# Five pairs' attention probabilities turned by VectorE and a DMA round trip, in a layer step on eight cores

## The chip, the cores and the metric

The kernel runs on the 8 cores of one Trainium2 chip. Each core has a TensorE (PE in the profile), a VectorE (DVE), a ScalarE (ACT), a GpSimd (POOL) and a SyncE (SP), and 16 DMA engines between its SBUF and the device's memory. All cores run the same program on their own inputs. The time is that of the device for one execution, in microseconds, and the slowest core sets it. TensorE's granted clock is given as a share of 2.4 GHz; its other level is 1.2 GHz, 0.5 in the profile.

## The reference

One layer of a streaming encoder: 1024 prompt frames and 64 sample frames with a past of 256, width 1024. A normalised input is projected once; branch A is attention with forget gates (16 heads of 64), branch B is retention (4 heads), both are gated, summed and projected, and an MLP follows. Cut to the attention of the prompt, the scores of a block of 128 queries are masked, normalised and multiplied with the values:

```python
s = jnp.einsum('bqhd,bkhd->bhqk', qi, k) * scale
s = s + (ci[..., :, None] - c_t[:, :, None, :])
s = jnp.where(kpos[None, :] <= qpos[:, None], s, -jnp.inf)
p = jax.nn.softmax(s, axis=-1)
return jnp.einsum('bhqk,bkhd->bqhd', p, v)
```

In the retention part the change concerns one product of the sample frames: the queries, with their decay, times the old state, `jnp.einsum('bnhk,hn,bhkv->bnhv', qf, q_dec, state)`.

## The kernel before

Each core owns 128 prompt frames and 8 sample frames as queries and sees all 1024 + 64 frames as keys. Its own frames come last in the core's order of keys, so the causal triangle lies in the last 128 columns of the scores. A product that must be exact to f32 is made of two f32r parts, a rounded one by ScalarE ("hi") and the rest by VectorE ("lo"), and takes three matmuls. Weights come in 512 KB tiles through a ring of five slots, later eleven, that SyncE loads in the order of the list `UNITS` (line 474). A slot is loaded again when the engine that read it last has counted up its semaphore `spent`. Everything is ordered by hand: each engine has one program, and semaphores join them.

Retention (up to about 290 us). For head i, TensorE runs `scores(i)`, `sample_scores(i)`, `keys(i + 1, 1)` (the second half of the next head's keys, 72 matmuls), `gates(i)` and `keys(i + 2, 0)`; the loop stands in lines 1539 to 1549. At i = 2, `old_state()` (line 1527, its matmuls are line 1536) stands between the key tile and the gates: 32 small matmuls on four tiles of the state, which sit in four of the ring's slots. The gate tiles that follow them in `UNITS` use those slots. The results go to two shared PSUM banks in turn; `shared_bank` (line 1418) makes TensorE wait until VectorE has emptied the use before the last. VectorE weighs the scores (line 1042), multiplies keys with cosine and sine (line 990), and GpSimd subtracts and adds these products to the rotated keys (lines 528 and 530). ScalarE loads two blocks of input rows for the next part (line 718) when the key tiles are through.

Attention (about 370 to 595 us). The 16 heads go in 8 pairs p, a stage each. TensorE's stage is, in order: `fox_scores(p)`, 8 matmuls of 512 columns into PSUM banks 3 to 6 with two mask matmuls between them (line 1689); `fox_keys(p + 1)`, 72 matmuls into banks 0 to 2; `turn_probs(p)`, sixteen 128x128 transposes of the scaled probabilities into banks 3 to 6 (line 1697); the entries of `ENTRIES[p + 1]`, which are value tiles of 24 matmuls, a query, and in stages 1, 3 and 5 a sample tile, in banks 0 to 2 in turn; and `probs_values(p)`, 16 matmuls (line 1708). In stages 6 and 7 gate tiles (`own`) stand in place of keys or entries.

Meanwhile VectorE takes the maximum of each row (line 1268), ScalarE the exponential with its sum (line 832), VectorE scales by the reciprocal (lines 1272 and 1274). After the transposes ScalarE rounds the turned probabilities from PSUM (line 856) and VectorE subtracts (line 1286). Between these stand the keys' parts (lines 793 and 1222), the rounding of the next key weights (lines 627 and 922) and the entries' parts (lines 777 and 1201), in the order that each engine's program gives. GpSimd copies the keys of a pair across (line 603) and stores them (line 606), and stores values (line 590).

Of the kernel before, what the change touches and what calls it, by code (L numbers as in the profile page):

```python
# [19 lines left out]
F32 = mybir.dt.float32  # L20
# [23 lines left out]
QUARTER = 32  # L44
HF, DF = 16, 64
PAIRS = HF // 2
HR, DK, DV = 4, 256, 512
# [135 lines left out]
def shared(use):  # L183
    return 7 - use % 2
# [36 lines left out]
def memory(nc):  # L221
# [74 lines left out]
    place("probs1", [P, TILES, 2, P], F32R)  # L296
    at[0] = base
    place("e", [P, 2, SEQ]); place("probs0", [P, TILES, 2, P], F32R)
# [46 lines left out]
def build(nc, ins, outs):  # L345
# [21 lines left out]
    rt_moved, rt_squared, tables_scaled = sem("rt_moved"), sem("rt_squared"), sem("tables_scaled")  # L367
# [3 lines left out]
    v_s_zeroed = sem("v_s_zeroed")  # L371
# [27 lines left out]
                                                 sem("e_scaled"))  # L399
    p_moved, p_rounded, p_split, pv_done, o_low, o_high = (sem("p_moved"), sem("p_rounded"), sem("p_split"),  # L400
                                                           sem("pv_done"), sem("o_low"), sem("o_high"))
    ps_copied, merged_step, gated = sem("ps_copied"), sem("merged_step"), sem("gated")
# [4 lines left out]
    o_inverse, o_kept, o_turned = sem("o_inverse"), sem("o_kept"), sem("o_turned")  # L407
# [50 lines left out]
    probs = lambda a: mem["probs1" if a else "probs0"]  # L458
    LAST_Y = U_VS[HR - 1][NV - 1]
# [52 lines left out]
    def _(pool):  # L512
# [73 lines left out]
        nc.gpsimd.memset(mem["v_s"][DEC:P, :], 0.0).then_inc(v_s_zeroed, 1)  # L586

        def values_out(g):
            pool.wait_ge(v_kept, g + 1)
            pool.dma_start(outs["v"][:, g * VW:(g + 1) * VW], mem["v_own"][:, 0:VW]).then_inc(v_out, 16)  # L590
        values_out(0)
        pool.wait_ge(logf_ready, 1)
        pool.dma_start(outs["logf"], mem["low"][:, OWN0:OWN0 + M]).then_inc(logf_out, 16)
        for p in range(PAIRS):
            pool.wait_ge(kf_rounded, 2 * NS * (p + 1))
            if p == 0:
                pool.wait_ge(v_s_zeroed, 1)
            for a in range(2):
                if 2 * p + a:
                    pool.wait_ge(k_doubled, 2 * p + a)  # L600
                else:
                    pool.wait_ge(fox_zeroed, 4)
                nc.gpsimd.tensor_copy(mem["k_st"][half(a), a, 0, :], mem["k_st"][half(a), a, 1, :].bitcast(F32))\  # L603
                    .then_inc(k_doubled, 1)
            pool.wait_ge(k_kept, 2 * p + 2)
            pool.dma_start(outs["k"][p], mem["k_own"][:]).then_inc(k_out, 16)
            if p in (2, 4, 6):
                values_out(p // 2)
        pool.dma_start(outs["ks"], mem["k_s"][:]).then_inc(k_out, 16)
# [6 lines left out]
    def _(act):  # L616
# [228 lines left out]
        for p in range(PAIRS):  # L845
            for a in range(2):
                exp(p, a)
            if p + 1 < PAIRS:
                keys_hi(p + 1)
            else:  # L850
                for o in range(GA_FIRST, DC):
                    gate_copy(o)
            for n in range(4):
                a, t0 = n // 2, 4 * (n % 2)
                act.wait_ge(p_moved, 4 * p + (4 if a else n + 1))
                nc.scalar.activation(probs(a)[:, t0:t0 + 4, 0, :], bank(3 + n).rearrange("p (t n) -> p t n", n=P), ACT.Copy)\
# [29 lines left out]
        act.wait_ge(o_turned, 1)  # L886
# [29 lines left out]
    def _(dve):  # L916
# [86 lines left out]
        dve.wait_ge(rt_squared, 1)  # L1003
        nc.vector.tensor_tensor(mem["kd_cols"][:, 0:TILES], mem["kd_cols"][:, 0:TILES], mem["rt2"][:, 0:TILES], ALU.mult)\
            .then_inc(bank_free, 1)
        dve.wait_ge(rt_squared, 2)
        own_rt2 = mem["rt2"][0:DEC, TILES:TILES + 1]
        nc.vector.tensor_tensor(mem["kd_cols"][0:DEC, TILES:TILES + 1], mem["kd_cols"][0:DEC, TILES:TILES + 1], own_rt2, ALU.mult)\
            .then_inc(bank_free, 1)
        nc.vector.tensor_scalar(mem["tab_s"][:], mem["tab_s"][:], own_rt2, None, ALU.mult).then_inc(tables_scaled, 1)  # L1010
# [47 lines left out]
        dve.wait_ge(tables_scaled, 1)  # L1058
# [217 lines left out]
        for p in range(PAIRS):  # L1276
            for a in range(2):
                row_max(2 * p + a, bank(3 + 2 * a, SEQ))
            for a in range(2):
                row_scale(2 * p + a, mem["e"][:, a, :])  # L1280
            if p + 1 < PAIRS:
                keys_lo(p + 1)
            for n in range(4):
                dve.wait_ge(p_rounded, 4 * p + n + 1)
                a, t0 = n // 2, 4 * (n % 2)
                nc.vector.tensor_tensor(probs(a)[:, t0:t0 + 4, 1, :], bank(3 + n).rearrange("p (t n) -> p t n", n=P),
                                        probs(a)[:, t0:t0 + 4, 0, :].bitcast(F32), ALU.subtract).then_inc(p_split, 1)
            if p + 2 < PAIRS:
                rest(SPLIT.index(U_K[p + 2]))
                for g, t in ENTRIES[p + 1]:  # L1290
# [16 lines left out]
        dve.wait_ge(p_moved, 4 * PAIRS + 1)  # L1307
# [4 lines left out]
        nc.vector.tensor_copy(mem["o_s"][:], bank(0, VW)).then_inc(o_kept, 1)  # L1312
        dve.wait_ge(o_turned, 1)
# [67 lines left out]
    def _(pe):  # L1381
# [289 lines left out]
        def fox_scores(p):  # L1671
# [29 lines left out]
        def probs_values(p):  # L1701
            pe.wait_ge(p_split, 4 * p + 4)
# [24 lines left out]
        for p in range(PAIRS):  # L1727
# [6 lines left out]
            turn_probs(p)  # L1734
# [13 lines left out]
        pe.wait_ge(p_split, 4 * PAIRS)  # L1748
# [27 lines left out]
        pe.wait_ge(v_s_zeroed, 1)  # L1776
# [12 lines left out]
        pe.wait_ge(o_kept, 1)  # L1789
        for odd in range(2):  # L1790
            last = nc.tensor.transpose(bank(1, P, odd * P), mem["o_s"][:, odd * P:(odd + 1) * P], mem["ident"][:])
        last.then_inc(o_turned, 1)
# [95 lines left out]
def program(nc, shapes):  # L1888
# [3 lines left out]
    build(nc, ins, {n: nc.dram_tensor(f"out_{n}", s, F32, kind="ExternalOutput").ap() for n, s in outs.items()})  # L1892
# [70 lines left out]
```

## Time and profile before

| | |
|---|---|
| three timed runs, median (lowest to highest) | 765.49 us (765.48 to 766.66) |
| profiled execution | 766.03 us; span of its slowest core, core 3: 764.2 us |
| spans of the other cores | 757.1 to 763.1 us |
| busy on core 3: TensorE | 746.7 us, 98% (weight loads 735.1 us) |
| VectorE, ScalarE, GpSimd | 331.1 us, 206.0 us, 86.1 us |
| chain that ended last | TensorE 93%, DMA 3%, VectorE 2%, ScalarE 1% |
| DMA | 118.05 MB, mean 154 GB/s |

Span and busy times are from the page of the profile, which describes one execution on the slowest core. "Busy" of TensorE counts pipelined matmuls and so overlaps; the chain of waits tells what the end hung on. In the rows, "x16" is a count of instructions, and what stands behind "<-" is what released a wait.

### The profile page before, as it was taken

The numbers are of one execution on the slowest core, as the hardware profiler recorded it, in microseconds if no ns is written. First come the engines' busy times: TensorE is split into PE (matmuls) and PEld (weight loads), VectorE is DVE, ScalarE is ACT, GpSimd is POOL, SyncE is SP. The second block draws the span as 40 slices with busy tenths as digits, with TensorE's granted clock in tenths as the row PEclk, the third lists the DMA queues.
The fourth block names the chain that finished last, engine by engine and source line by source line (L and its number), as shares of the span: only waits on it lengthen the run. The fifth ranks groups of instructions, "written<-read, shape, count | busy, mean of one in ns | idle before, by whom it ended". The sixth has DMA issues, their size and how long they took to land.

```text
span 764.2 us, 13317 instructions; the slowest of 8 cores (757.1 to 764.2 us)
## 1 busy us (share of the span) xinstructions
PE 746.7 (98%) x5669; PEld 735.1 (96%) x5669; DVE 331.1 (43%) x698; ACT 206.0 (27%) x412; POOL 86.1 (11%) x101
## 2 busy tenths in 40 slices
PE   8999999969999999999999999999999999999996
PEld 7899999969999999999999999999999999999996
DVE  4855414123678463243464555544444234332011
ACT  4831101003333113213244434333343301111000
POOL 0344323220000004001011001010120000000000
PEclk9999999989999999999999999999999999999998
DMA  8871424265220685175012111210346888888860
GB/s 242 284 249 56 126 96 141 81 199 170 66 90 15 212 282 152 57 268 172 32 59 66 56 60 34 89 59 1 127 139 250 284 300 269 289 282 285 287 222 30
DMA packets 33434, 118.05 MB, mean 154 GB/s; under 512 B 4296, under 2 KB 4872, under 8 KB 33376
## 3 DMA queue, kind: packets, MB, share of 16 engines
q1 hardware_dynamic: 30384, 109.01, 43.0%
q0 software_dynamic: 2272, 6.26, 2.4%
q10 hardware_dynamic: 720, 1.95, 1.0%
q8 instruction: 45, 0.74, 0.4%
q14 instruction: 13, 0.11, 0.0%
HBM read 114.76 MB, written 2.43 MB: 153 GB/s over the span
## 4 chain that ended last, share of the span: by engine, by line
PE 93%; DMA 3%; DVE 2%; ACT 1%; SPq 1%; issue 0%; DVEq 0%
PE psum L1395 40%; PE psum L1412 22%; PE psum L1640 12%; PE psum L1563 7%; PE psum L1708 2%; PE psum L1513 2%; PE psum L1697 2%; DMA x<-in_x_t 2%; DMA ring<-in_w_ret 1%; DVE rs L939 1%; PE psum L1690 1%; PE psum L1646 1%; PE psum L1687 1%; PE psum L1809 0%; ACT sq L640 0%
## 5 line engine op out<-in xcount | busy, mean ns | idle before, releaser
L1412 PE MATMUL psum<-h,wk 128*128 128x384 f32 (+1 forms) x576 | 97.5, 329 | 0.0
L1412 PEld LDWEIGHTS psum<-h,wk 128*128 128x128 f32 x576 | 96.7, 188 | 0.3
L1640 PE MATMUL psum<-wv,h 128*128 128x256 f32 (+1 forms) x768 | 95.6, 284 | 0.0
L1640 PEld LDWEIGHTS psum<-wv,h 128*128 128x128 f32 x768 | 93.4, 188 | 0.0
L1395 PE MATMUL psum<-h_own,ring 128*128 128x136 f32 x656 | 82.1, 285 | 6.2 <-DMA ring<-in_w_ret 6.2
L1395 PEld LDWEIGHTS psum<-h_own,ring 128*128 128x128 f32 x656 | 80.4, 196 | 7.2 <-issue 6.8
L1412 PE MATMUL psum<-h,w_hi 128*128 128x384 f32 (+1 forms) x288 | 70.7, 329 | 0.0
L1412 PEld LDWEIGHTS psum<-h,w_hi 128*128 128x128 f32 x288 | 50.6, 188 | 0.2
L1412 PE MATMUL psum<-h,w_lo 128*128 128x384 f32 (+1 forms) x144 | 47.1, 327 | 0.0
L1563 PE MATMUL psum<-s_hi,hf_hi 128*128 128x384 f32 (+1 forms) x128 | 40.5, 317 | 0.0
L603 POOL CAST k_st<-k_st 64x1024 fp32r<-64x1024 f32 x16 | 16.7, 1041 | 210.9 <-ACT k_st L793 210.4
L1222 DVE TENSOR_TENSOR k_st<-psum,k_st 64x384 fp32r<-64x384 f32 (+1 forms) x48 | 24.5, 510 | 35.3 <-ACT k_st L793 34.2
L1563 PE MATMUL psum<-s_hi,hf_lo 128*128 128x384 f32 (+1 forms) x128 | 39.6, 310 | 0.0
L1563 PE MATMUL psum<-s_lo,hf_hi 128*128 128x384 f32 (+1 forms) x128 | 39.6, 309 | 0.0
L793 ACT ACTIVATE k_st<-psum 64x384 fp32r<-64x384 f32 (+1 forms) x48 | 21.6, 450 | 57.1 <-PE psum L1412 56.6
L1395 PE MATMUL psum<-u,late 128*128 128x136 f32 x288 | 34.0, 279 | 0.0
L1395 PE MATMUL psum<-h,late 128*128 128x136 f32 x288 | 33.8, 279 | 0.0
L1395 PEld LDWEIGHTS psum<-u,late 128*128 128x128 f32 x288 | 33.7, 190 | 0.0
L1395 PEld LDWEIGHTS psum<-h,late 128*128 128x128 f32 x288 | 33.6, 190 | 0.0
L1395 PE MATMUL psum<-sh,ring 128*128 128x136 f32 x256 | 31.0, 279 | 0.0
L1395 PEld LDWEIGHTS psum<-sh,ring 128*128 128x128 f32 x256 | 30.6, 190 | 0.2
L1395 PE MATMUL psum<-ob,ring 128*128 128x136 f32 x256 | 30.2, 280 | 0.0
(283 smaller groups left out, 1200.3 us busy)
## 6 DMA issues: line engine op xcount, KB each, us to landing
ring<-in_w_common SPq DMA_DIRECT2D x71, 512.0 KB, 5.0
ring<-in_w_ret SPq DMA_DIRECT2D x66, 512.0 KB, 4.9
late<-in_w_common SPq DMA_DIRECT2D x54, 512.0 KB, 5.3
x<-in_x_t SPq DMA_DIRECT2D x7, 544.0 KB, 13.0
hf<-in_x_rows SPq DMA_DIRECT2D x6, 576.0 KB, 4.0
table<-in_table POOLq DMA_DIRECT2D x4, 512.0 KB, 3.6
hf<-in_x_rows ACTq DMA_DIRECT2D x2, 576.0 KB, 7.5
ring<-in_w_ret SPq DMA_DIRECT2D x4, 256.0 KB, 10.9
```

The source lines that it names most:

```text
L603: nc.gpsimd.tensor_copy(mem["k_st"][half(a), a, 0, :], mem["k_st"][half(a), a, 1, :].bitcast(F32))\
L793: nc.scalar.activation(mem["k_st"][half(a), a, 1, t0:t0 + w], bank(s, w)[half(a)], ACT.Copy)\
L939: nc.vector.tensor_tensor(mem["rs"][:], mem["rs"][:] if c >= 2 else mem["sq"][:, 0, :], mem["sq"][:, c % 2, :], ALU.add)\
L1222: nc.vector.tensor_tensor(mem["k_st"][half(1 - a), a, 0, t0:t0 + w], bank(s, w)[half(a)], mem["k_st"][half(a), a, 1, t0:t0 + w].bitcast(F3 ...
L1395: last = mm(out, w[:, c * P:(c + 1) * P], rhs(c), start=start and c == 0, stop=stop and c == DC - 1)
L1412: last = mm(out, a[:, c, :], mem["h"][:, b, c, t0:t0 + w], start=(c == 0 and m == 0), stop=(c == DC - 1 and m == 2))
L1513: last = mm(bank(b, P, t * P), mem["k_rot"][:, a, t0:t0 + P], mem["q_rot"][:, 2 * i + a, 0:OWN_P], start=a == 0, stop=a == 1)
L1563: last = mm(out, a, b, start=(t == 0 and m == 0), stop=(t == TILES - 1 and m == 2))
L1640: last = mm(bank(b, n), mem["h"][:, k, c, t * P:(t + 1) * P], mem["wv"][:, a, c, 0:n], start=(c == 0 and m == 0), stop=(c == DC - 1 and m ...
L1646: last = mm(bank(b, n), mem["h_s"][:, c].rearrange("p m n -> p (m n)"), mem["wv"][:, a, c, 0:n], start=(c == 0 and a == 0), stop=(c == DC ...
L1697: last = nc.tensor.transpose(bank(3 + 2 * a + t // 4, P, (t % 4) * P), mem["e"][:, a, t * P:(t + 1) * P], mem["ident"][:])
L1708: last = mm(bank(7, 2 * P, 2 * P * a), mem["v"][:, HOME[p, t], a].rearrange("p m n -> p (m n)"), probs(a)[:, t].rearrange("p m n -> p (m n ...
```

## The change

- Pairs 1 to 5 (`MOVED`) are no longer turned by TensorE. VectorE turns each half of the pair, 128x1024, in blocks of 32x32, behind the scale. GpSimd stores both halves in device memory (512 KB each), waits for the stores, and loads them back in eight pieces of 32 partitions, so that the blocks land turned as a whole. ScalarE rounds each half from SBUF, VectorE subtracts; on both engines this split stands behind the third entry of the stage (`MOVE_BEHIND`) and waits there for all loads.
- The turned probabilities get another order in SBUF, for all pairs: runs of 32 queries, of which four stand 1 KB apart. `probs_values` reads them so.
- `old_state()` goes ahead of `keys(i + 1, 1)`, on VectorE its copy goes ahead of `products(i + 1)`.
- The two mask matmuls of each pair are gone; VectorE adds the mask to the last 128 columns of the scores in PSUM, ahead of the maximum.
- Some semaphores are shared, so that the new ones find room, and one small product of VectorE (`tab_s`) moves up by two instructions near 54 us.
- `fox_scores(p)` waits for the pair before: for its exponentials, and for the split only where that pair is turned by TensorE.

```diff
+MOVED = range(1, PAIRS - 2)
+MOVE_BEHIND = 3
+SPLITS = [sum(2 if q in MOVED else 4 for q in range(p)) for p in range(PAIRS + 1)]
+TURNS = [sum(0 if q in MOVED else 4 for q in range(p)) for p in range(PAIRS + 1)]
...
-    place("probs1", [P, TILES, 2, P], F32R)
+    place("probs1", [P, 2, QUARTERS, TILES, QUARTER], F32R)
     at[0] = base
-    place("e", [P, 2, SEQ]); place("probs0", [P, TILES, 2, P], F32R)
+    place("turned1", [P, SEQ]); place("moved1", [P, SEQ])
+    at[0] = base
+    place("e", [P, 2, SEQ])
+    probs_at = at[0]
+    place("turned0", [P, SEQ]); place("moved0", [P, SEQ])
+    at[0] = probs_at
+    place("probs0", [P, 2, QUARTERS, TILES, QUARTER], F32R)
...
+        def move_quarters(p):
+            k = MOVED.index(p)
+            for a in range(2):
+                pool.wait_ge(e_turned, 2 * k + a + 1)
+                pool.dma_start(turns[k, a], turned(a)[:]).then_inc(e_stored, 16)
+            pool.wait_ge(e_stored, 32 * (k + 1))
+            for a in range(2):
+                blocks = turns[k, a].rearrange("(i q) (j n) -> j q i n", i=QUARTERS, j=QUARTERS)
+                for j in range(QUARTERS):
+                    pool.dma_start(moved(a)[quarter(j)].rearrange("q (i n) -> q i n", i=QUARTERS), blocks[j]).then_inc(e_moved, 16)
...
             if p in (2, 4, 6):
                 values_out(p // 2)
+            if p in MOVED:
+                move_quarters(p)
...
-            for n in range(4):
+            for n in range(4) if p not in MOVED else ():
...
-                for g, t in ENTRIES[p + 1]:
+                for n, (g, t) in enumerate(ENTRIES[p + 1]):
+                    if p in MOVED and n == MOVE_BEHIND:
+                        act.wait_ge(e_moved, 2 * 16 * QUARTERS * (MOVED.index(p) + 1))
+                        for a in range(2):
+                            nc.scalar.activation(probs_flat(a, 0), moved(a)[:], ACT.Copy).then_inc(p_rounded, 1)
                     entry_hi(g, t)
...
             weigh_sample(i)
-            products(i + 1)
             if i == HR - 2:
                 wait_done(dve, U_ST[-1])
                 nc.vector.tensor_copy(mem["old_rows"][:], bank(shared(B_OLD), VW)).then_inc(bank_free, 1)
+            products(i + 1)
             gates(i)
...
             for a in range(2):
-                row_max(2 * p + a, bank(3 + 2 * a, SEQ))
+                n, own_keys = 2 * p + a, bank(3 + 2 * a, P, SEQ - P)
+                dve.wait_ge(scored, n + 1)
+                nc.vector.tensor_tensor(own_keys, own_keys, mem["tri_r"][:].bitcast(F32), ALU.add).then_inc(masked, 1)
+                dve.wait_ge(masked, n + 1)
+                row_max(n, bank(3 + 2 * a, SEQ))
             for a in range(2):
                 row_scale(2 * p + a, mem["e"][:, a, :])
+                if p in MOVED:
+                    dve.wait_ge(e_scaled, 2 * p + a + 1)
+                    nc.vector.transpose(turned(a)[:].rearrange("p (j t n) -> p t j n", j=QUARTERS, n=QUARTER), mem["e"][:, a, :])\
+                        .then_inc(e_turned, 1)
...
+                    if p in MOVED and n == MOVE_BEHIND:
+                        for a in range(2):
+                            dve.wait_ge(p_rounded, SPLITS[p] + a + 1)
+                            nc.vector.tensor_tensor(probs_flat(a, 1), moved(a)[:], probs_flat(a, 0).bitcast(F32), ALU.subtract)\
+                                .then_inc(p_split, 1)
                     entry_lo(g, t)
...
             sample_scores(i)
-            keys(i + 1, 1)
             if i == HR - 2:
                 old_state()
+            keys(i + 1, 1)
...
-                pe.wait_ge(p_split, 4 * p)
+                pe.wait_ge(exped, 2 * p)
+                if p - 1 not in MOVED:
+                    pe.wait_ge(p_split, SPLITS[p])
...
-                    if s == 1:
-                        mm(out[:, BANK - P:BANK], mem["ident_r"][:], mem["tri_r"][:], start=False, stop=False)
...
-                              probs(a)[:, t].rearrange("p m n -> p (m n)"), start=t == 0, stop=t == TILES - 1)
+                              probs(a)[:, :, :, t, :], start=t == 0, stop=t == TILES - 1)
...
-            turn_probs(p)
+            if p not in MOVED:
+                turn_probs(p)
```

## Rows read from the trace of the kernel before

**Rows 1.** Chain of waits in order of time, stage 2: start, us, what.

```profile
419.96 1.91 PE psum L1646 x16
...
425.86 12.01 PE psum L1412 x72
437.88 1.75 PE psum L1697 x16
439.62 2.85 PE psum L1640 x24
442.47 1.85 PE psum L1395 x16
444.32 8.56 PE psum L1640 x72
452.88 1.91 PE psum L1708 x16
```

**Rows 2.** The same view around the old-state products.

```profile
144.57 12.05 PE psum L1412 x72
...
157.26 9.37 DMA ring<-in_w_ret
166.76 6.84 PE psum L1395 x32
```

**Rows 3.** The same view between 282 and 290 us.

```profile
282.83 3.72 PE psum L1395 x32
...
288.49 0.50 PE psum L1590 x2
```

**Rows 4.** Windows: stretch, busy by engine with counts, granted clock, DMA share, GB/s.

```profile
166.00:173.60 7.60, 6.84 (x34) 6.87 (x35) 0.36 (x1) 0.28 (x1) 0.00 (x0) 0.56 0.91 304
...
289.00:292.00 3.00, 3.00 (x27) 3.00 (x27) 2.08 (x5) 2.77 (x10) 2.34 (x4) 1.00 0.97 305
```

**Rows 5.** SyncE's waits: us in total, times, longest.

```profile
SPq L474 <- PE psum L1536: 26.4, 1, 26.4
```

**Rows 6.** Timeline of the scores of stage 2: start, us, engine, line, operation.

```profile
423.85 0.40 PE L1690 MATMUL psum<-k_st,q_st 128*128 128x512 f32 x1
...
424.08 0.40 PE L1687 MATMUL psum<-k_st,q_st 128*128 128x512 f32 x1
...
424.38 0.45 PE L1690 MATMUL psum<-k_st,q_st 128*128 128x512 f32 x1
```

**Rows 7.** Groups of VectorE by form, stages 1 to 5: busy, mean ns, idle.

```profile
L1274 DVE TENSOR_SCALAR e<-e,inv 128x1024 f32<-128x1024 f32 x10 | 7.5, 754 | 0.3
L922 DVE TENSOR_TENSOR wk<-ring,wk 128x1024 fp32r<-128x1024 f32 x5 | 6.1, 1215 | 0.0
...
L1218 DVE COPY k_own<-psum 128x128 f32<-128x128 f32 x5 | 1.5, 291 | 10.8 <-ACT k_st L793 10.8
```

**Rows 8.** Timeline around the old-state products.

```profile
144.28 0.69 DVE L1042 TENSOR_TENSOR s_tmp<-psum,table 128x512 f32<-128x512 f32 x1 [1.04 <-PE psum L1513]
...
156.56 1.93 PE L1536 MATMUL psum<-ring,qd 128*32 128x256 f32 x32
...
159.25 0.86 POOL L530 TENSOR_TENSOR k_rot<-prods 128x320 f32<-128x320 f32 x1
```

**Rows 9.** The page's DMA issues: count, KB each, us to landing.

```profile
table<-in_table POOLq DMA_DIRECT2D x4, 512.0 KB, 3.6
...
out_state<-state POOLq DMA_DIRECT2D x1, 512.0 KB, 7.0
```

**Rows 10.** Timeline of stage 2 behind the scores.

```profile
426.62 2.36 DVE L1268 TENSOR_REDUCE neg_max<-psum 128x1 f32<-128x1024 f32 x2
...
429.01 1.12 ACT L832 ACTIVATE e<-psum,neg_max 128x1024 f32<-128x1024 f32 x1
```

**Rows 11.** Timeline of GpSimd: one of four issues in a row.

```profile
569.22 0.54 POOL L609 DMA_DIRECT2D out_ks<-k_s  x1
```

**Rows 12.** Line 590, four stores of 128 KB by GpSimd.

```profile
DMA to landing us min/median/max: 2.0/4.6/5.3
```

More of the change, by code:

```diff
@@ L44 @@
 QUARTER = 32
+QUARTERS = P // QUARTER
 HF, DF = 16, 64
 PAIRS = HF // 2
+MOVED = range(1, PAIRS - 2)
+MOVE_BEHIND = 3
+SPLITS = [sum(2 if q in MOVED else 4 for q in range(p)) for p in range(PAIRS + 1)]
+TURNS = [sum(0 if q in MOVED else 4 for q in range(p)) for p in range(PAIRS + 1)]
 HR, DK, DV = 4, 256, 512
@@ L342, in memory, with build @@
     return tensors
-def build(nc, ins, outs):
+def build(nc, ins, outs, turns):
     es = ExitStack()
@@ L366, in build @@
                                                    sem("inverted"))
-    rt_moved, rt_squared, tables_scaled = sem("rt_moved"), sem("rt_squared"), sem("tables_scaled")
+    rt_moved, rt_squared = sem("rt_moved"), sem("rt_squared")
     h_rounded, h_split, own_ready, own_normed = sem("h_rounded"), sem("h_split"), sem("own_ready"), sem("own_normed")
@@ L370, in build @@
                                                     sem("h_re_split"))
-    v_s_zeroed = sem("v_s_zeroed")
     cs_loaded, q_prods, q_rotated = sem("cs_loaded"), sem("q_prods"), sem("q_rotated")
@@ L399, in build @@
                                                  sem("e_scaled"))
+    e_turned, e_stored, e_moved = sem("e_turned"), sem("e_stored"), sem("e_moved")
     p_moved, p_rounded, p_split, pv_done, o_low, o_high = (sem("p_moved"), sem("p_rounded"), sem("p_split"),
                                                            sem("pv_done"), sem("o_low"), sem("o_high"))
+    masked = sem("masked")
     ps_copied, merged_step, gated = sem("ps_copied"), sem("merged_step"), sem("gated")
@@ L406, in build @@
                                                  sem("y_out"))
-    o_inverse, o_kept, o_turned = sem("o_inverse"), sem("o_kept"), sem("o_turned")
+    o_inverse = sem("o_inverse")
     def wait_loaded(engine, u):
@@ L458, in build, with probs_turned @@
     probs = lambda a: mem["probs1" if a else "probs0"]
+    turned = lambda a: mem["turned1" if a else "turned0"]
+    moved = lambda a: mem["moved1" if a else "moved0"]
+    probs_flat = lambda a, m: probs(a)[:, m].rearrange("p i t n -> p (i t n)")
+    def probs_turned(a, m, t0):
+        return probs(a)[:, m, :, t0:t0 + 4, :].rearrange("p i t n -> p t i n")
     LAST_Y = U_VS[HR - 1][NV - 1]
@@ L585, in _ @@
         pool.wait_ge(fox_zeroed, 4)
-        nc.gpsimd.memset(mem["v_s"][DEC:P, :], 0.0).then_inc(v_s_zeroed, 1)
+        nc.gpsimd.memset(mem["v_s"][DEC:P, :], 0.0).then_inc(fox_zeroed, 1)
         def values_out(g):
@@ L596, in _ @@
             if p == 0:
-                pool.wait_ge(v_s_zeroed, 1)
+                pool.wait_ge(fox_zeroed, 5)
             for a in range(2):
@@ L852, in _ @@
                     gate_copy(o)
-            for n in range(4):
+            for n in range(4) if p not in MOVED else ():
                 a, t0 = n // 2, 4 * (n % 2)
-                act.wait_ge(p_moved, 4 * p + (4 if a else n + 1))
-                nc.scalar.activation(probs(a)[:, t0:t0 + 4, 0, :], bank(3 + n).rearrange("p (t n) -> p t n", n=P), ACT.Copy)\
+                act.wait_ge(p_moved, TURNS[p] + (4 if a else n + 1))
+                nc.scalar.activation(probs_turned(a, 0, t0),
+                                     bank(3 + n).rearrange("p (t i n) -> p t i n", t=4, n=QUARTER), ACT.Copy)\
                     .then_inc(p_rounded, 1)
@@ L885, in _ @@
         merge_gate(2 * DC - 2)
-        act.wait_ge(o_turned, 1)
+        act.wait_ge(p_moved, TURNS[PAIRS] + 2)
         nc.scalar.activation(sample_out(0), turned_out(0), ACT.Copy).then_inc(o_low, 1)
@@ L1001, in _ @@
             query(o)
-        dve.wait_ge(rt_squared, 1)
+        dve.wait_ge(rt_squared, 2)
+        own_rt2 = mem["rt2"][0:DEC, TILES:TILES + 1]
+        nc.vector.tensor_scalar(mem["tab_s"][:], mem["tab_s"][:], own_rt2, None, ALU.mult)
         nc.vector.tensor_tensor(mem["kd_cols"][:, 0:TILES], mem["kd_cols"][:, 0:TILES], mem["rt2"][:, 0:TILES], ALU.mult)\
             .then_inc(bank_free, 1)
-        dve.wait_ge(rt_squared, 2)
-        own_rt2 = mem["rt2"][0:DEC, TILES:TILES + 1]
         nc.vector.tensor_tensor(mem["kd_cols"][0:DEC, TILES:TILES + 1], mem["kd_cols"][0:DEC, TILES:TILES + 1], own_rt2, ALU.mult)\
             .then_inc(bank_free, 1)
-        nc.vector.tensor_scalar(mem["tab_s"][:], mem["tab_s"][:], own_rt2, None, ALU.mult).then_inc(tables_scaled, 1)
         wait_done(dve, U_QR[-1])
@@ L1056, in gates @@
                     rest(2 * i + 2 + o - GATES[i][0])
-        dve.wait_ge(tables_scaled, 1)
+        dve.wait_ge(bank_free, B_RT + 2)
         for n in range(2):
@@ L1277, in _ @@
             for a in range(2):
-                row_max(2 * p + a, bank(3 + 2 * a, SEQ))
+                n, own_keys = 2 * p + a, bank(3 + 2 * a, P, SEQ - P)
[3 more added lines that the diff above has]
+                row_max(n, bank(3 + 2 * a, SEQ))
             for a in range(2):
                 row_scale(2 * p + a, mem["e"][:, a, :])
+                if p in MOVED:
+                    dve.wait_ge(e_scaled, 2 * p + a + 1)
+                    nc.vector.transpose(turned(a)[:].rearrange("p (j t n) -> p t j n", j=QUARTERS, n=QUARTER), mem["e"][:, a, :])\
+                        .then_inc(e_turned, 1)
             if p + 1 < PAIRS:
                 keys_lo(p + 1)
-            for n in range(4):
-                dve.wait_ge(p_rounded, 4 * p + n + 1)
+            for n in range(4) if p not in MOVED else ():
+                dve.wait_ge(p_rounded, SPLITS[p] + n + 1)
                 a, t0 = n // 2, 4 * (n % 2)
-                nc.vector.tensor_tensor(probs(a)[:, t0:t0 + 4, 1, :], bank(3 + n).rearrange("p (t n) -> p t n", n=P),
-                                        probs(a)[:, t0:t0 + 4, 0, :].bitcast(F32), ALU.subtract).then_inc(p_split, 1)
+                nc.vector.tensor_tensor(probs_turned(a, 1, t0), bank(3 + n).rearrange("p (t i n) -> p t i n", t=4, n=QUARTER),
+                                        probs_turned(a, 0, t0).bitcast(F32), ALU.subtract).then_inc(p_split, 1)
             if p + 2 < PAIRS:
                 rest(SPLIT.index(U_K[p + 2]))
-                for g, t in ENTRIES[p + 1]:
+                for n, (g, t) in enumerate(ENTRIES[p + 1]):
+                    if p in MOVED and n == MOVE_BEHIND:
[3 more added lines that the diff above has]
+                                .then_inc(p_split, 1)
                     entry_lo(g, t)
@@ L1306, in _ @@
         row_scale(HF, mem["es"][:])
-        dve.wait_ge(p_moved, 4 * PAIRS + 1)
+        dve.wait_ge(p_moved, TURNS[PAIRS] + 1)
         nc.vector.memset(mem["ps_t"][DEC:P, 2, :], 0.0)
@@ L1311, in _ @@
         dve.wait_ge(pv_done, PAIRS + 1)
-        nc.vector.tensor_copy(mem["o_s"][:], bank(0, VW)).then_inc(o_kept, 1)
-        dve.wait_ge(o_turned, 1)
+        nc.vector.tensor_copy(mem["o_s"][:], bank(0, VW)).then_inc(ps_copied, 1)
+        dve.wait_ge(p_moved, TURNS[PAIRS] + 2)
         nc.vector.tensor_copy(sample_out(1), turned_out(1)).then_inc(o_high, 1)
@@ L1701, in probs_values @@
         def probs_values(p):
-            pe.wait_ge(p_split, 4 * p + 4)
+            pe.wait_ge(p_split, SPLITS[p + 1])
             pe.wait_ge(tile_taken, max(ENTRY[p // 2, t] for t in range(TILES)) + 1)
@@ L1745, in _ @@
             probs_values(p)
-        pe.wait_ge(p_split, 4 * PAIRS)
+        pe.wait_ge(p_split, SPLITS[PAIRS])
         pe.wait_ge(k_kept, 2 * PAIRS)
@@ L1775, in _ @@
         own(U_GB[GB_FIRST + 3], O_GB + GB_FIRST + 3, h_own)
-        pe.wait_ge(v_s_zeroed, 1)
+        pe.wait_ge(fox_zeroed, 5)
         pe.wait_ge(ps_copied, 1)
@@ L1788, in _ @@
             own(U_GB[o], O_GB + o, h_own)
-        pe.wait_ge(o_kept, 1)
+        pe.wait_ge(ps_copied, 2)
         for odd in range(2):
             last = nc.tensor.transpose(bank(1, P, odd * P), mem["o_s"][:, odd * P:(odd + 1) * P], mem["ident"][:])
-        last.then_inc(o_turned, 1)
+        last.then_inc(p_moved, 1)
         own(U_GB[DC - 1], O_GB + DC - 1, h_own)
@@ L1891, in program @@
             "state": (P, NV * 2 * P)}
-    build(nc, ins, {n: nc.dram_tensor(f"out_{n}", s, F32, kind="ExternalOutput").ap() for n, s in outs.items()})
+    turns = nc.dram_tensor("turns", (len(MOVED), 2, P, SEQ), F32, kind="Internal").ap()
+    build(nc, ins, {n: nc.dram_tensor(f"out_{n}", s, F32, kind="ExternalOutput").ap() for n, s in outs.items()}, turns)
 def kernel(x_prompt, x_sample, cache_fox_k, cache_fox_v, cache_fox_logf, state_ret,
```

## The prediction

> **What bounds the kernel now.** The page comes first: TensorE is busy 746.7 of 764.2 us and the chain that ended last is 93% TensorE, so time is won only by taking work or waits from its stream. The profiled execution took 766.03 us, 1.83 us more than its span; the three timed runs have their median at 765.49 us, 0.54 us lower.
>
> I then read the chain of waits in order of time at the two places that the change touches. In the attention stages it is TensorE without a gap. In stage 2 [rows 1] the reader sees the next keys 12.01 us, sixteen transposes 1.75 us, a value tile 2.85 us, a query 1.85 us, three more value tiles 8.56 us, and probabilities times values 1.91 us; stages 1, 3 and 5 have a sample tile of 1.91 us as well. In the retention part the chain leaves TensorE [rows 2]: after the old-state products it waits for a weight tile until 166.76, and then 32 matmuls take 6.84 us. The same 32 take 3.72 us elsewhere [rows 3], and the windows say why [rows 4]: the granted clock is 0.56 from 166.0 to 173.6 us, so mostly the lower level (1.2 GHz of 2.4), right after TensorE had stood. SyncE's waits name the cause [rows 5]: it stood 26.4 us until the old-state products let go of their ring slots, and the tile that TensorE lacks is queued behind that.
>
> **The change, part by part.**
>
> *Transposes.* Five pairs lose sixteen each: 5 x 1.75 = 8.75 us of TensorE [rows 1]. This counts in full if what replaces them is ready when probabilities meet values.
>
> *Mask.* Sixteen 128-column matmuls go. In the timeline [rows 6] two score matmuls start 0.23 us apart, and 0.30 us with a mask between them: 0.07 each, 1.1 us together (bounds: 0, and the whole 0.30 each, 4.8 us; I take the difference, which is read in place). On VectorE each pair gets two adds on 128x128 of PSUM. The nearest row is the 0.29 us copy of that shape [rows 7]; with the handover to the maximum I take 0.36 (bounds 0.2 and 0.5). In pairs 0, 6 and 7, still turned by TensorE, the scaled probabilities come 0.7 us later, some 6.0 us after the scores. Pairs 0 and 6 have 12 us of keys over that, pair 7 four gate tiles of 1.85; uncovered it would cost 0.7 us each.
>
> *Old state ahead of the key tile.* TensorE is through with the sample scores at 144.57 [rows 2]. The moved products need the bank that VectorE's second weighing leaves at 144.97 [rows 8]: with the handover 0.5 us of new wait, and the keys are queued behind it. The products take the 1.93 us they took before [rows 8]. Their four slots are free at 147 instead of 158, so four loads go out before the keys instead of after them. Even at 7.0 us, which 512 KB took beside ring loads [rows 9], they land by 154, and the gate tiles come at 159. So the second gate tile's wait goes, from 160.4 (158.5 and one tile of 1.85) to 166.76, 6.4 us, and with it the slow clock, 6.84 - 3.72 = 3.1 us: 9.5 - 0.5 = 9.0 us. Next late could be the last head's rotated keys: GpSimd ends them at 160.1 [rows 8], 3.5 us after the keys, and three gate tiles, 5.6 us, cover that with 2 us to spare. GpSimd's decay table, loaded in the same stretch, now meets the four ring loads. At 7.0 us instead of 3.6 [rows 9] it would add 3.4 us to GpSimd's work before the rotation, which has its slack earlier, while the keys run; I cost it at nothing, at worst 1.5 us.
>
> *The round trip.* I count from the end of a pair's scores (0) in an even stage, where VectorE is latest. It begins at 0.8 [rows 10]. Mask 0.36, maximum 1.2, mask, maximum: 4.0. Scale with its reciprocal 0.9, then a transposition, which no row shows. For 128x1024 of f32 VectorE's rows give 0.75 (one source) and 1.22 (two) [rows 7]; I take 1.22, bounds 0.75 and twice 1.22. The second half's exponential is done by 5.4 [rows 10], so VectorE goes straight on: scale, transposition, with the handovers 8.5. The store of 512 KB: 3.6 us is the table load from the same queue, 7.0 the state store beside ring loads [rows 9]. Ring traffic comes mid-stage, so 3.6: stored at 12.1. Then GpSimd issues eight loads, 0.54 us each [rows 11], the last at 16.0. A 128 KB transfer of this queue lands 2.0 to 5.3 us after its issue [rows 12]; as the ring loads of the next key tile and query now start near 15 to 17, I take the median 4.6: 20.6. ScalarE has the third entry behind it by then (TensorE ends it at 12.0 + 2.85 + 1.85 + 2.85 = 19.6). Its first cast, taken like the exponential at 1.12, ends at 21.7; VectorE's two subtractions (1.22 each, [rows 7]) at 22.9 and 24.1. TensorE wants them at 12.0 + 2.85 + 1.85 + 8.56 = 25.3, in odd stages at 27.2. The trip is hidden, with 1.2 us to spare in stages 2 and 4 and 3.1 us in 1, 3 and 5. Cost: nothing.
>
> Behind the new wait on VectorE and ScalarE stand entries four to six. TensorE has three banks for them, which the first three have freed, so it runs on; the next keys need a bank only some 4 us after the deadline. Behind GpSimd's waits stand the next pair's two copies, wanted near 27, and it is free at 16.5. SyncE's queue is not passed.
>
> The Trainium skill (DMA: Bandwidth & Descriptors, section Rules for kernel authors) advises one 128-partition transfer in place of transfers to parts of the partitions, which speaks against eight quarter loads. By it two loads would do, and at 0.54 us an issue the six others lengthen the trip by 3.2 us, which the sum above already carries.
>
> *Probabilities times values.* The moving operand becomes runs of 32 elements, in all eight pairs. No row shows such an operand. The 128 matmuls now take 0.119 us each [rows 1]: the change lies between nothing and as much again, 0 to 15.2 us. I take 0, the order within a run being the same.
>
> The Trainium skill (SBUF — State Buffer, section Door 1: The DMA port swizzle) says access keeps its full rate while consecutive elements share 16-byte lines, four f32; a run of 32 would then cost nothing. No run here shows it yet.
>
> Sum: 8.75 + 1.1 + 9.0 = 18.9 us. From 766.03 that gives 747.2, from the median 746.6; I say 747.
>
> **Rivals.**
>
> *A. The trip is late by a little.* If GpSimd needs twice 0.54 us for a load whose pattern has one dimension more than any of the trace, 3.8 us join the trip: 27.9. TensorE then stands 2.6 us in two stages and 0.7 in three, 7.3 us: 754. A stand of 1.9 us, from 286.55 to 288.49 [rows 3], leaves the clock at 1.00 [rows 4], so no more is added. For: 1.2 us is thin, and three kinds of instruction in the trip are unmeasured. Against: the ring moves little in these stages.
>
> *B. Slower: the trip is late by much.* With every upper bound (transpositions +2.4, store +3.4, landing +0.7) the split ends at 30.6, 5.3 us late in two stages and 3.4 in three: 20.8 us against the 18.9 saved, 768. If each stand is followed by the slow clock of [rows 2], 3.1 us a stage more, 783. It decides from a mean lateness of 3.8 us, or of 0.7 us if the clock falls each time. Against: all bounds must meet, and 7.0 and 5.3 us were taken beside ring loads.
>
> *C. The strided operand costs.* At twice the time per matmul 747 + 15.2 = 762. For it nothing in the trace speaks; against it, that the run is long.
>
> *D. Moving the old state doesn't pay.* If another wait takes the place of the ring's (the table, the input rows for the next part), TensorE keeps the 9 us: 756. Against: [rows 5] and the cover worked out above.
>
> **How the numbers follow.** Forecast 0.62 (its own range 744 to 750), A 0.20, B 0.07, C 0.05, D 0.06; the predicted time is the forecast's 747. At the low end stands the larger mask price (3.7 us more, of which I allow 3.5), at the high end A and D: 743.5 to 756.5, which leaves out B, C and little else. Less than 0.2%, 1.5 us, a measurement of this kernel can't tell from no change. Forecast, A, C and D are faster by more than that, 0.93, of which I give 0.02 to mixtures that end near the old time: faster 0.91, same 0.02, slower 0.07.
>
> **What would show it.** From 144 to 175 us a granted clock of 1.00, no wait for a ring tile, the last head's scores near 164.5. In stages 1 to 5 no transposes on TensorE, each stage 1.9 us shorter, no idle time ahead of probabilities times values; if there is, the chain will lead from there to the moved halves and A or B holds. VectorE's transposition near 1.2 us, the store near 3.6 us, the last load near 4.6 us, GpSimd's issues at 0.54. Probabilities times values at 0.119 us a matmul, else C. What would make the prediction wrong altogether is TensorE standing in every stage ahead of them.

## The result and the profile after

The changed kernel takes 750.74 us (median of nine runs; one was disturbed, at 767.20, so the ratio goes by the eight others, which lie from 748.93 to 751.60 with their median at 750.18) beside 765.48 for the kernel before on the same chip. The ratio is 0.980, with an interval of 0.9788 to 0.9812: it is faster by 2.0%, some 15 us. Forecast were 747 us, with 743.5 to 756.5 as the range. The time lies in the range, but 0.7 us above the 744 to 750 that the forecast gave as its own (0.2 us by the median of the eight). The profiled execution took 749.66 us. Four of the eight runs stand above it, at 750.7 to 751.6, with a slowest core that takes 1 to 2 us longer; none of these four was profiled.

From the page of the changed kernel: the span, the busy times, the chain by engine, and the DMA issues with count, KB each and us to landing.

```profile
span 747.9 us, 13199 instructions; the slowest of 8 cores (742.9 to 747.9 us)
...
PE 734.8 (98%) x5573; PEld 722.8 (97%) x5573; DVE 345.9 (46%) x714; ACT 206.3 (28%) x402; POOL 115.6 (15%) x151
...
PE 85%; DMA 5%; DVE 5%; ACT 1%; issue 1%; POOL 1%; SPq 1%; DVEq 0%; ACTq 0%
...
turns<-turned POOLq DMA_DIRECT2D x10, 512.0 KB, 3.0
moved<-turns POOLq DMA_DIRECT2D x40, 128.0 KB, 3.9
```

TensorE's busy time fell by 11.9 us, from 746.7. But its share of the chain fell from 93% to 85%, while DMA rose from 3% to 5% and VectorE from 2% to 5%: the end now hangs more on what runs beside TensorE's stream. Two places tell how. The first is the old state, in the chain of waits in order of time (start, us, what) of the changed kernel:

```profile
144.75 0.50 issue
145.25 1.93 PE psum L1584 x32
147.18 12.06 PE psum L1460 x72
159.24 5.56 PE psum L1443 x48
164.80 3.57 PE psum L1561 x32
```

and in its windows (stretch, busy by engine with counts, granted clock, DMA share, GB/s):

```profile
145.00:160.00 15.00, 14.75 (x112) 14.02 (x113) 4.55 (x12) 0.63 (x1) 6.19 (x7) 1.00 0.61 176
160.00:175.00 15.00, 15.00 (x133) 14.85 (x131) 7.41 (x16) 4.64 (x10) 3.44 (x4) 1.00 0.71 227
```

The products stand ahead of the keys, the gate tiles follow the keys without a gap, and the ring wait of [rows 2] is gone. The granted clock is 1.00, where it was 0.56 [rows 4]. The last head's scores start at 164.80 instead of at 173.60 (166.76 + 6.84 in [rows 2]).

The second place is the way of the probabilities of pair 2. Three rows of VectorE's timeline in the changed kernel (start, us, engine, line, operation) show the mask's addition, the second maximum and the second transposition:

```profile
415.93 0.28 DVE L1315 TENSOR_TENSOR psum<-psum,tri_r 128x128 f32<-128x128 f32 x1
...
417.71 1.23 DVE L1303 TENSOR_REDUCE neg_max<-psum 128x1 f32<-128x1024 f32 x1
...
421.94 1.25 DVE L1322 STREAM_TRANSPOSE turned<-e 128x1024 f32<-128x1024 f32 x1
```

From there the chain of waits of the changed kernel goes through the trip, and does so again in stage 4:

```profile
423.48 2.92 DMA turns<-turned
...
426.69 3.14 POOL moved L618 x6
429.98 0.54 POOL moved L618
430.52 7.44 DMA moved<-turns
437.99 1.07 ACT probs L896
439.08 2.37 DVE probs L1337 x2
441.50 2.17 PE psum L1756 x16
...
445.49 12.00 PE psum L1460 x72
...
491.96 6.83 DMA moved<-turns
...
502.33 2.18 PE psum L1756 x16
...
506.34 12.00 PE psum L1460 x72
```

The last of the eight loads goes out at 430.52 and lands 7.44 us later. ScalarE's cast and VectorE's subtractions stand behind it, and TensorE behind them. TensorE's waits in the changed kernel (us in total, times, longest) give the price:

```profile
PE psum L1756 <- DVE probs L1337: 1.8, 2, 1.2
```

The other cores show the same wait, from nothing (core 6) to 2.5 us in total (core 7), and always in stages 2 and 4.

### The profile page after: what moved, and what is told of

The parts are those of the page before. It is cut to its first block, busy times and chain, and to the rows that moved or that the text cites. A ratio compares the mean times of both kernels' runs of the same rounds, so it can differ in the third digit from the quotient of the medians.

```text
span 747.9 us, 13199 instructions; the slowest of 8 cores (742.9 to 747.9 us)
## 1 busy us (share of the span) xinstructions
PE 734.8 (98%) x5573; PEld 722.8 (97%) x5573; DVE 345.9 (46%) x714; ACT 206.3 (28%) x402; POOL 115.6 (15%) x151
## 3 DMA queue, kind: packets, MB, share of 16 engines
q10 hardware_dynamic: 720, 1.95, 1.0%
## 4 chain that ended last, share of the span: by engine, by line
PE 85%; DMA 5%; DVE 5%; ACT 1%; issue 1%; POOL 1%; SPq 1%; DVEq 0%; ACTq 0%
PE psum L1443 39%; PE psum L1460 19%; PE psum L1688 9%; PE psum L1611 8%; PE psum L1561 2%; DMA moved<-turns 2%; DMA x<-in_x_t 2%; PE psum L1756 2%; DVE rs L975 1%; PE psum L1694 1%; DMA ring<-in_w_ret 1%; POOL moved L618 1%; DMA turns<-turned 1%; PE psum L1737 1%; PE psum L1738 1%
## 5 line engine op out<-in xcount | busy, mean ns | idle before, releaser
L1443 PE MATMUL psum<-h_own,ring 128*128 128x136 f32 x656 | 78.8, 279 | 0.0
L1443 PEld LDWEIGHTS psum<-h_own,ring 128*128 128x128 f32 x656 | 77.4, 190 | 0.5 <-ACT rs L704 0.4
L632 POOL CAST k_st<-k_st 64x1024 fp32r<-64x1024 f32 x16 | 18.2, 1134 | 79.3 <-ACT k_st L824 78.5
```

Source lines behind the costliest of these rows:

```text
L1443: last = mm(out, w[:, c * P:(c + 1) * P], rhs(c), start=start and c == 0, stop=stop and c == DC - 1)
```

## Why the loads land late, and the experiments

Two views of the changed kernel point to a cause. SyncE's timeline shows two ring loads of 512 KB, the first of which goes out in the same instant as the last quarter:

```profile
430.52 1.60 SPq L492 DMA_DIRECT2D ring<-in_w_common  x2
```

That is no chance of one core: in stages 2 and 4 the two come within 0.2 us of each other in all eight cores, when VectorE's subtraction for the next key tile (line 958, done at 430.49) lets go of the slot. In stages 1, 3 and 5 of this core the ring loads follow 1.3 us behind the last quarter, and the longest landing there is 5.0 to 6.1 us.

By DMA queue (packets, MB, share of 16 engines) GpSimd's queue (q0) and SyncE's (q1) fill the engines together between 430 and 438 us:

```profile
q0 software_dynamic: 310, 0.80, 50.7%
q1 hardware_dynamic: 283, 1.03, 38.1%
```

My theory was therefore that the trip loses its time to the ring loads of the next key tile and query, and that without them it is hidden. The rivals: the trip is too long whatever else moves; the price stands elsewhere, in the strided operand or in VectorE's longer way; the move of the old state pays less than was said. The first four kernels below stand beside 766.15 us for the kernel before, the other four beside 766.42, so ratios compare them best; that of the changed kernel is 0.980.

**The old state, from both sides.** First the changed kernel with this part undone, on TensorE and VectorE:

```diff
+            keys(i + 1, 1)
             if i == HR - 2:
                 old_state()
-            keys(i + 1, 1)
```

> The changed kernel with the old state multiplied behind the key tile again. Theory (moving it took a wait of 6 us and the slow clock behind it out of the slowest cores' stream, some 9 us): the wait of 3 to 6 us for the ring tile is back, granted clock near 0.56 behind it, time 758 to 760 us. Rival (most of the shortfall against the forecast lies here, because the cores that are slowest now never had the long wait): 753 to 756 us.

Measured: 758.77 us (757.17 to 761.16), ratio 0.9905, interval 0.9889 to 0.9920. The chain of waits of this kernel and its window show why:

```profile
156.68 11.11 DMA ring<-in_w_ret
167.92 6.47 PE psum L1443 x32
```

```profile
166.00:174.00 8.00, 6.08 (x31) 6.11 (x32) 0.36 (x1) 0.28 (x1) 0.00 (x0) 0.56 0.78 269
```

The ring wait is back, and with it the clock of 0.56 behind the stand. Then the kernel before with this part alone:

> The kernel before with nothing but the old state moved ahead of the key tile, on TensorE and VectorE. Theory: 756 to 758 us, no wait for a ring tile near 160 us, clock 1.00 there. Rival (the gain goes to the cores that were not last): 760 us or more.

Measured: 757.53 us (757.12 to 757.72), ratio 0.9887, interval 0.9872 to 0.9902. The two brackets agree: the ratios differ by 0.0105 in the first (0.9905 - 0.980, 8.0 us) and by 0.0113 in the second (8.6 us), for a part that was costed at 9.0. One warning of the prediction nearly came true. In the chain of waits of this second kernel the decay table takes 9.95 us beside the ring loads, more than the 7.0 that were allowed for it. The chain goes on from it over GpSimd's rotated keys and, not shown, VectorE's products to the gate tile and the last scores:

```profile
146.41 9.95 DMA table<-in_table
156.45 1.89 POOL table L547
158.34 0.96 POOL k_rot L528
159.30 0.97 POOL k_rot L530
...
162.36 2.12 PE psum L1395 x16
164.48 3.57 PE psum L1513 x32
```

TensorE's waits show none from 158 to 168 us, so the cover held, but little of its 2 us is left: GpSimd ends the last rotated keys at 163.81, 0.7 us ahead of the last scores, and the gate tile at 162.36 starts as soon as VectorE is done.

**No trip** (e3_no_trip). The core of the edit:

```diff
-            if p in MOVED:
-                move_quarters(p)
...
-    act.wait_ge(e_moved, 2 * 16 * QUARTERS * (MOVED.index(p) + 1))
+    act.wait_ge(e_turned, 2 * (MOVED.index(p) + 1))
```

> The changed kernel without the stores and loads of the round trip: the split works on what VectorE left in SBUF, behind the third entry as before, so the attention of pairs 1 to 5 is not the reference's. Theory (TensorE stands 0 to 2.5 us a core ahead of probabilities times values in stages 2 and 4, for the last loads): that idle time is gone, 748.5 to 749.5 us. Rival (the trip costs nothing, the rest is elsewhere): 750 to 751 us, as the changed kernel.

Measured: 747.23 us (746.98 to 747.68), ratio 0.9754, interval 0.9741 to 0.9768. The trip costs 3.5 us (0.0046 of 766), more than the 1.8 us of stand that the profiled execution of the changed kernel shows, and more than I had expected here (748.5 to 749.5). The kernel leaves out the stores and the loads, so its attention is not the reference's, and it serves to price the trip alone.

**The ring loads held** (e4_ring_held). SyncE holds the loads into the slots of the next key tile and query until the trip's loads have landed. Nothing else changes.

```diff
+HELD = {u + RING: MOVED.index(p) for p in MOVED for u in (U_K[p + 2], U_QF[p + 2])}
...
+            if u in HELD:
+                sp.wait_ge(e_moved, 2 * 16 * QUARTERS * (HELD[u] + 1))
```

> The changed kernel in which SyncE issues the two ring loads that fall in the middle of stages 1 to 5 (the slots of the next key tile and query) only when the moved quarters have landed. Theory (the last quarters land late because they share the DMA engines with these 1 MB): the last load lands 2 to 3 us after its issue instead of about 7, no idle time ahead of probabilities times values, 748.5 to 749.7 us. Rival (eight loads in pieces of 1 KB are slow by themselves): landing stays at 5 us or more and the time at 750 to 751 us.

Measured: 747.24 us (746.97 to 747.59), ratio 0.9754, interval 0.9741 to 0.9767: the same as without any trip, and again below what was expected. SyncE's timeline in this kernel shows the two loads in stage 2 after the landing, not before it:

```profile
435.14 0.80 SPq L495 DMA_DIRECT2D ring<-in_w_common  x2
```

By DMA queue, from 430 to 436 us, GpSimd's queue has the engines to itself, and they are less than half full:

```profile
q0 software_dynamic: 253, 0.64, 44.9%
```

The landing of the quarter loads of stage 2, first in the changed kernel, with the duration of their issues in ns:

```profile
L618 POOL DMA_DIRECT2D moved<-turns x8: 550/553/572, 426.7 to 430.5; - x8
...
DMA to landing us min/median/max: 2.8/4.1/7.4
```

then with the ring loads held:

```profile
DMA to landing us min/median/max: 2.8/3.5/4.7
```

The longest goes from 7.4 to 4.7 us; over the eight cores it is 6.1 to 7.6 us in the changed kernel and 4.5 to 5.2 with the ring loads held. The chain of waits with the ring loads held is TensorE alone in stage 2 (and 4):

```profile
414.87 12.00 PE psum L1463 x72
...
431.58 8.55 PE psum L1691 x72
440.14 1.91 PE psum L1759 x16
...
443.87 12.00 PE psum L1463 x72
...
503.80 12.00 PE psum L1463 x72
```

Stage 2 lasts 29.00 us here (443.87 - 414.87). In the changed kernel it lasts 30.44 (445.49 - 415.05, where the last score matmul ends). Stages 3 and 4 together last 59.93 us here (503.80 - 443.87) and 60.85 there (506.34 - 445.49). That makes 1.44 + 0.92 = 2.4 us: the 1.8 us of stand, and twice a quarter of a microsecond in the sixteen products after it (2.17 and 2.18 us instead of 1.91). It is all but the whole difference of the two spans, 747.9 - 745.3 = 2.6.

**Which ring loads, and would an earlier start do as well?** The first of these kernels holds the ring loads in stages 2 and 4 alone:

```diff
-HELD = {u + RING: MOVED.index(p) for p in MOVED for u in (U_K[p + 2], U_QF[p + 2])}
+HELD = {u + RING: MOVED.index(p) for p in (2, 4) for u in (U_K[p + 2], U_QF[p + 2])}
```

> The ring loads are held for the trip in stages 2 and 4 alone, not in 1, 3 and 5. My theory: TensorE stands only in stages 2 and 4, which are 1.9 us shorter, so this is worth all that e4_ring_held is: 747.0 to 747.6. Rival: late landings in the odd stages, or ring loads that come too late in them, have a part in the shortfall: 748.5 to 750.5, or, if holding in the odd stages costs something itself, below 746.8.

Measured: 747.64 us (747.31 to 747.82), ratio 0.9756, interval 0.9742 to 0.9771. So the odd stages, which have a sample tile more in front of the products, have no measurable part in it. The next leaves the ring loads as they are and starts half of the quarter loads sooner:

```diff
-                pool.dma_start(turns[k, a], turned(a)[:]).then_inc(e_stored, 16)
-            pool.wait_ge(e_stored, 32 * (k + 1))
+                pool.dma_start(turns[k, a], turned(a)[:]).then_inc(state_t_loaded if a else e_stored, 16)
             for a in range(2):
+                pool.wait_ge(state_t_loaded if a else e_stored, 16 * (k + 1 + a))
```

The semaphore `state_t_loaded` has had its one use by then.

> The changed kernel, ring loads as they are; only the four loads of a pair's first head now wait for that head's store alone and not for both. In the trace of the changed kernel the first store goes out 2.1 us ahead of the second, so the last of the eight loads should go out about 2.2 us sooner, at 428.3 instead of 430.5 in stage 2, just when SyncE's two ring loads are not yet out (430.5). My theory (the late landing is caused by meeting the ring loads): the last load lands in some 4.6 us or less, TensorE does not stand, 747.0 to 748.0. Rival: the loads are late for a reason of their own (their rows, their queue), then the trip gains only what is issued sooner, 7.4 us of landing stay, and TensorE still stands in part of the cores: 748.5 to 750.

Measured: 747.95 us (747.01 to 748.76), ratio 0.976, interval 0.9746 to 0.9775. GpSimd's timeline of this kernel in stage 2, then SyncE's:

```profile
424.84 4.38 POOL L618 DMA_DIRECT2D moved<-turns  x8 [0.65 <-DMA turns<-turned]
...
431.40 0.90 SPq L492 DMA_DIRECT2D ring<-in_w_common  x2
```

The eight issues take 4.38 us as before, but the last goes out at 428.7 (424.84 + 7 x 0.55). Counted from the end of the scores (415.22 in this core) that is 13.5 us instead of 15.5, 2.0 us sooner and 2.7 us ahead of the ring loads. Of these 2.7 us, 0.7 come from the ring loads themselves, which go out later: GpSimd is free sooner, its cast of the keys (line 632) now runs beside VectorE's subtraction for the next key tile (line 958), and the subtraction takes 1.95 us here where it took 1.23 with the cast behind it. The longest landing of the eight is 4.2 us in this core, and no core shows TensorE standing ahead of these products. The rival said that 7.4 us would stay; that is refuted. Both together:

> Both: the first head's loads behind its own store, and the ring loads of the next tile held until the trip has landed. My theory: with the ring loads held the trip is wholly beside TensorE's work (e4_ring_held equals e3_no_trip), so nothing more is to be had: 747.0 to 747.5. Rival: the trip still costs something in e4_ring_held in the slowest core: below 746.5.

Measured: 747.51 us (747.06 to 747.84), ratio 0.9755, interval 0.9741 to 0.9770. Nothing more shows: once the trip is off the path, shortening it brings nothing.

**The mask alone.** The kernel with the ring loads held, its mask back on TensorE:

```diff
+                    if s == 1:
+                        mm(out[:, BANK - P:BANK], mem["ident_r"][:], mem["tri_r"][:], start=False, stop=False)
...
-                dve.wait_ge(scored, n + 1)
-                nc.vector.tensor_tensor(own_keys, own_keys, mem["tri_r"][:].bitcast(F32), ALU.add).then_inc(masked, 1)
-                dve.wait_ge(masked, n + 1)
```

> The kernel of e4_ring_held, with the causal mask back on TensorE (16 matmuls of the identity and the mask, as before the change) and out of VectorE. My theory: 16 x 0.07 = 1.1 us more than e4_ring_held's 747.24, so 748.2 to 748.6. Rival: VectorE's addition of 0.28 us stands ahead of each pair's maxima and gives back on the scores' way what TensorE saves, so the mask's place is worth nothing: 747.0 to 747.5.

Measured: 749.31 us (748.77 to 751.97), ratio 0.9785, interval 0.9767 to 0.9803, against 0.9754. One of its four runs, 751.97, is far from the others. Beside the two other kernels with held loads and the same 766.42 us before (747.64 and 747.51) it takes 1.7 to 1.8 us more; the spans of the two profiled executions, 746.9 and 745.3, differ by 1.6. Expected were 1.1, and the rival of no cost falls. The timeline of this kernel's scores shows what I had read by half:

```profile
382.53 0.40 PE L1737 MATMUL psum<-k_st,q_st 128*128 128x512 f32 x1
382.77 0.22 PE L1739 MATMUL psum<-tri_r,ident_r 128*128 128x128 f32 x1
382.83 0.44 PE L1740 MATMUL psum<-k_st,q_st 128*128 128x512 f32 x1
383.11 0.39 PE L1737 MATMUL psum<-k_st,q_st 128*128 128x512 f32 x1
```

Two score matmuls around a mask start 0.30 us apart (382.53, 382.83), as in [rows 6]. But the next one then starts 0.28 later instead of 0.23. So a mask takes 0.07 + 0.05 = 0.12 us, sixteen 1.9 us. The whole of stage 2 bears it out: 29.25 us here (444.75 - 415.50) and 29.00 with two masks less.

## Why the prediction was right, and where it was not

**Old state: right, with one warning too mild.** The scores of the last head start 8.8 us sooner by the chains, costed at 9.0; 8.0 and 8.6 us of the time by the two experiments. The new wait was put at 0.5 us and is 0.50. The decay table, put at 7.0 us at worst, took 9.95 in the kernel with this part alone, and used up most of the cover.

**Transposes: right.** Five times 1.75 us went. With the ring loads held, stage 2 takes 29.00 us, and before it took 31.0: from 425.86 [rows 1] to 456.88, where the next keys begin in the same chain. The 2.0 us between them are 1.75 and the masks.

**Mask: mis-sized.** 0.12 instead of 0.07 us each: 1.9 us (1.6 by the spans) instead of 1.1. [rows 6] held the first score matmul behind the mask, not the second.

**Strided operand: right.** Sixteen products take 1.91 us [rows 1], and 1.91 us with runs of 32 (440.14 above), so rival C falls. The rule of the Trainium skill (SBUF — State Buffer, section Door 1: The DMA port swizzle), by which such a run should cost nothing, agrees with the trace for this operand.

**The round trip: the step that failed is the landing of the last load.** Counted from the end of the scores of pair 2 (415.05), in us:

| step | predicted | trace of the changed kernel |
|---|---|---|
| VectorE begins | 0.8 | 0.9 |
| second maximum done | 4.0 | 3.9 |
| second half turned | 8.5 | 8.1 |
| second store landed | 12.1 | 11.4 |
| last load issued | 16.0 | 15.5 |
| last load landed | 20.6 | 22.9 |
| first cast done | 21.7 | 24.0 |
| split done | 24.1 | 26.4 |
| wanted by TensorE | 25.3 | 25.3 |

Up to the issue every step came on time (within 0.1 us) or 0.4 to 0.7 us early; the transposition at 1.25 us is inside its bounds, and the store at 2.9 is below the 3.6 that was taken. Then the landing, 7.4 us against 4.6, turned 1.2 us to spare into 1.2 us of stand (441.50 less the wait is 440.3). The other cores landed their longest load of this stage in 6.1 to 7.6 us. I had seen that the ring loads start near 15 to 17 and took the median of [rows 12]. Its longest, 5.3 us, was too short as an upper bound too. What the row lacked was not the ring loads. Three of its four stores go out 0.6 us behind two ring loads and land in 4.6, 5.3 and 4.6 us; the fourth, at 301 us, meets none and lands in 2.0. The timeline of the kernel before shows the first of the three:

```profile
410.81 0.95 SPq L474 DMA_DIRECT2D ring<-in_w_common  x2
...
411.42 0.54 POOL L590 DMA_DIRECT2D out_v<-v_own  x1 [2.95 <-DVE v_own L1200]
```

But each of these stores goes out alone, and the load that is wanted is the last of eight on its queue, in pieces of 1 KB. Without ring loads such a last load takes 4.7 us (4.5 to 5.2 over the cores), where the lone store took 2.0; how much of that is the queue and how much the pieces wasn't separated. So 4.6 us was the price of one of two delays, and the load met both. An estimate that adds them, 2.0 + (4.7 - 2.0) + (4.6 - 2.0) = 7.3 us, comes near the 7.4; it sets stores beside loads and was not tested.

The Trainium skill has a rule that I should have put beside it: each DMA engine takes turns between the queues that have work, packet by packet (DMA: Bandwidth & Descriptors, section Queues, rings and completion order). The two queues do share the engines, at 50.7% and 38.1% over the 8 us. Even turns don't show: from 434.0 to 434.5 us 47 packets of SyncE's queue start and 1 of GpSimd's, from 436 to 437 us 85 and 4. Whether GpSimd's queue had packets ready then, the trace doesn't tell. The rule of the Trainium skill that the prediction put there (DMA: Bandwidth & Descriptors, section Rules for kernel authors), one transfer of 128 partitions in place of parts, would have let the last load go out 3.2 us sooner by the prediction's estimate; 2.0 us sooner was enough in the experiment, but two loads in place of eight were not tried.

**Rival A** foresaw a trip late by a little, but for another reason, GpSimd's issue. That takes 0.55 us and not twice 0.54, so its mechanism is refuted, and its price, 7.3 us, was twice too high. In stages 1, 3 and 5 the 3.1 us to spare were enough. No slower clock followed the stands; the windows around the two in core 1 of the changed kernel show 1.00:

```profile
441.00:444.00 3.00, 2.50 (x19) 2.42 (x20) 1.11 (x3) 0.30 (x1) 0.00 (x0) 1.00 0.00 0
502.00:505.00 3.00, 2.67 (x19) 2.58 (x20) 0.98 (x4) 0.48 (x2) 0.00 (x0) 1.00 0.03 5
```

Rivals B and D fall with the experiments, D by its 8.0 and 8.6 us.

**The sum.** 18.9 us were forecast, and with the trip hidden the gain is 18.9 us (766.15 - 747.24). The terms are not the same: 8.75 for the transposes, 1.9 instead of 1.1 for the mask, and 8.6 instead of 9.0 for the old state make 19.25, so that the close agreement is partly luck. What the changed kernel lacks of it is the landing: 3.5 us by the ratios, of which 2.4 stand in two stages of the profiled execution. The remaining 1 us goes with the longer four of the eight runs. The three kernels that hold the ring loads in stages 2 and 4, with the mask on VectorE, have no run above 747.9, and the one with the early half none above 748.8. What the slowest core does in the longer runs wasn't profiled and stays open; the kernel with the mask on TensorE had one such run, 751.97, although its ring loads were held, so the ring loads can't be named as its only cause.

**A kernel that beats both** is the changed one with the ring loads held: 747.24 us, 0.9754 of the kernel before.

## What to carry to other kernels

A transfer that is hidden by a slim margin is to be sized by all that is under way when it lands, and not by the median of a row that had only part of it: count what its own queue has in front of it, look up what every other queue issues within the next few microseconds, and whose wait ends then. Where a transfer on the path meets one that has time, hold the second with a wait; here a wait on SyncE was worth as much as taking the whole round trip out. And the cost of an inserted matmul is read over all that follow it until the old rhythm is back, not to the next one alone.

## What the runs showed that was not expected

- Two ring loads of 512 KB that start with a 128 KB load, the last of eight, delay its landing from 4.7 us to 7.4.
- VectorE's subtraction for a key tile of 128x1024 takes 1.23 us in the changed kernel and 1.92 on average in the attention stages of the kernel with the early half, where GpSimd's cast of the keys runs beside it.
- VectorE's transposition of 128x1024 f32 in blocks of 32x32 takes 1.25 us, as much as an operation with two sources of that size (1.22).
- A mask matmul of 128 columns between score matmuls of 512 delays the second matmul behind it as well, by 0.05 us.
- Sixteen products that follow a stand of 0.6 to 1.2 us take 2.17 us instead of 1.91, at a granted clock of 1.00.
